# Routing and token gather by tile of 128 tokens, the first tile under the output projection, in a two-layer transformer with a mixture of experts

**Profile.** The page is one execution under the profiler, slowest core; times in us unless marked ns, Lnnn a source line. Parts: engine busy times, 40 slices in busy tenths (PEclk is TensorE's granted clock), DMA queues, the critical chain, the costliest instruction groups (busy, mean ns, idle before and its releaser), DMA issues.

```text
span 804.7 us, 8401 instructions
## 1 busy us (share of the span) xinstructions
PE 738.4 (92%) x3226; PEld 368.3 (46%) x3226; DVE 222.3 (28%) x733; ACT 138.7 (17%) x383; POOL 39.3 (5%) x50
## 2 busy tenths in 40 slices
PE   7999995999999988988999999995999999988985
PEld 4447543533333332334988866543533333332331
DVE  0248435211011110104011489436211011110104
ACT  0228400210010100000002178401210010100000
POOL 0100000000000000001300043000000000000000
PEclk9999995999999999999999999997999999999998
DMA  8992147089999999999925230047079999999981
GB/s 331 411 367 88 38 186 299 1 336 428 429 424 428 428 428 427 429 366 391 355 110 209 68 141 2 14 196 314 0 324 430 427 426 428 430 428 427 426 364 67
DMA packets 26600, 237.80 MB, mean 295 GB/s; under 512 B 2256, under 2 KB 4608, under 8 KB 13888
## 3 DMA queue, kind: packets, MB, share of 16 engines
q1 hardware_dynamic: 25344, 232.86, 70.4%
q0 software_dynamic: 1216, 4.38, 1.4%
HBM read 236.18 MB, written 1.05 MB: 295 GB/s over the span
## 4 chain that ended last, share of the span: by engine, by line
PE 72%; DMA 16%; DVE 8%; issue 3%; ACT 1%; ACTq 0%; DVEq 0%; SPq 0%
PE bank L810 32%; DMA weight_slots<-in_moe_w 15%; PE bank L739 7%; PE bank L993 5%; PE bank L821 5%; PE bank L794 4%; PE bank L933 4%; PE bank L901 2%; PE bank L1013 2%; DVE work L1321 2%; DVE work L1700 2%; PE bank L1032 1%; PE bank L1044 1%; PE bank L1080 1%; DVE x_tok L1353 1%
## 5 line engine op out<-in xcount | busy, mean ns | idle before, releaser
L810 PE MATMUL bank<-weight_slots,work 128*64 128x512 f32 x1056 | 300.7, 604 | 10.2 <-DMA weight_slots<-in_moe_w 7.8
L810 PE MATMUL bank<-work 128*64 128x512 f32 x480 | 172.5, 602 | 11.6 <-DMA weight_slots<-in_moe_w 10.4
L810 PEld LDWEIGHTS bank<-weight_slots,work 128*64 128x64 f32 x1056 | 97.4, 139 | 159.0 <-issue 159.0
L1151 ACT ACTIVATE work<-bank 128x512 f32<-128x512 f32 (+3 forms) x108 | 50.3, 486 | 316.8 <-PE bank L848 164.0
L810 PEld LDWEIGHTS bank<-work 128*64 128x64 f32 x480 | 52.6, 138 | 86.6 <-issue 85.0
L1509 DVE TENSOR_TENSOR work<-work,bank 128x512 f32<-128x512 f32 x16 | 11.0, 688 | 236.8 <-PE bank L810 236.8
L821 PE MATMUL bank<-work 128*128 128x512 f32 x128 | 61.5, 606 | 0.0
L739 PE MATMUL bank<-weight_slots,work 128*128 128x512 f32 x128 | 57.2, 597 | 0.0
L993 PE MATMUL bank<-xT,weight_slots 128*128 128x256 f32 x192 | 43.6, 389 | 0.0
L1519 DVE COPY work<-bank 128x512 f32<-128x512 f32 x16 | 11.1, 692 | 111.0 <-PE bank L810 111.0
L993 PEld LDWEIGHTS bank<-xT,weight_slots 128*128 128x128 f32 x192 | 37.5, 196 | 5.3
(11 more groups left out here) (168 smaller groups left out, 620.2 us busy)
## 6 DMA issues: line engine op xcount, KB each, us to landing
weight_slots<-in_moe_w SPq DMA_DIRECT2D x66, 2048.0 KB, 22.8
work<-in_moe_w SPq DMA_DIRECT2D x30, 2048.0 KB, 23.8
weight_slots<-in_nsa_w_in SPq DMA_DIRECT2D x4, 2048.0 KB, 16.4
weight_slots<-in_mla_w_o SPq DMA_DIRECT2D x2, 2048.0 KB, 31.7
weight_slots<-in_nsa_w_o SPq DMA_DIRECT2D x2, 2048.0 KB, 8.0
weight_slots<-in_mla_w_kvb SPq DMA_DIRECT2D x1, 2048.0 KB, 20.3
work<-in_ln POOLq DMA_DIRECT2D x4, 512.0 KB, 10.8
work<-in_ln SPq DMA_DIRECT2D x4, 512.0 KB, 4.5
```

The costliest lines, as they stand in the source:

```text
L810: ins = pe.matmul(out[CAP * x:CAP * (x + 1), :], src[:, k, CAP * x:CAP * (x + 1)], ws[x][:, k, cols], start=(k == 0), stop=(k == chunks - 1))
L1151: return act.activation(out, in_, ACT.Copy)
```

**Old kernel.**

| | before |
|---|---|
| time, median of 3 | 807.41 us (806.44 to 807.73) |
| time of the profiled execution | 806.55 us |
| span in its profile | 804.7 us |
| TensorE busy | 738.4 us (92%) |
| VectorE busy | 222.3 us (28%) |
| ScalarE busy | 138.7 us (17%) |
| GpSimd busy | 39.3 us (5%) |
| mean granted TensorE clock | 0.968 |
| moved by DMA | 237.80 MB, 295 GB/s over the span |
| chain of waits, by kind | TensorE 72%, DMA 16%, VectorE 8%, issue 3% |

**Reference program.**

```python
x = layer_norm(DN_ALPHA * x + mixer(x), ln1_g[i], ln1_b[i])
y = hier_moe(x, ...); x = layer_norm(DN_ALPHA * x + y, ln2_g[i], ln2_b[i])

def hier_moe(x, wg, bg, we, be, w1, w3, w2):       # 4 groups of 4 experts, D 1024, FF 512
    pg = softmax(xt @ wg + bg); g_top = argmax(pg); pg_top = pg[g_top]
    le = (einsum('nd,gde->nge', xt, we) + be)[g_top]
    top_v, top_i = top_k(softmax(le), 2)
    top_v = top_v / sum(top_v)
    expert_id = g_top * 4 + top_i
    gate = sum(one_hot(expert_id, 16) * top_v * pg_top)
    for e in range(16):
        y = y + gate[:, e:e + 1] * ((silu(xt @ w1[e]) * (xt @ w3[e])) @ w2[e])
```

**Patch.** The output projection of the second tile is interleaved with transposes, logits and lists of the first tile. Routing runs per tile: VectorE's sorted maxima (`max`, `max_index`) give the group and the two experts; a matmul with `tri` and one with `before` (how many entries lie in lower experts) give list positions within the tile. `xs` becomes two lists of 256, one per tile; an expert's inputs are joined in `xe` by two copies, the second at the number kept from the first tile. The first pair's inputs are taken from the gather's banks in four parts. In the NSA layer, values and gates come ahead of the queries, with the loads reordered, and the constants are loaded in three parts, the last for the NSA layer alone.

```diff
     def experts(l):
-        plan.add(f"logitsT{l}", 0)
-        plan.add(f"logits{l}", 1)
-        plan.add(f"count{l}", 2)
-        plan.add(f"position{l}", 3)
-        for k in range(KD):
-            plan.add(f"gather{l}{k}", k % 4)
+        for n, b in (("logitsT", 0), ("logits", 1), ("list", 0), ("place", 1)):
+            plan.add(f"{n}{l}0", b)
+        for q in range(4):
+            plan.add(f"gather{l}0{q}", 4 + q)
+        for n, b in (("logitsT", 0), ("logits", 3), ("list", 2), ("place", 1)):
+            plan.add(f"{n}{l}1", b)
+        for q, b in enumerate((0, 3, 2, 1)):
+            plan.add(f"gather{l}1{q}", b)
...
-NSA_SLOTS = {"q0": (3, "nq1"), "q1": (4, "nq3"), "c": (5, "vc"), "phi_kw": (0, "kw"), "vwg": (1, "vwg1"), "s": (2, "vs"),
+NSA_SLOTS = {"vwg": (3, "vwg1"), "q0": (4, "nq1"), "q1": (5, "nq3"), "c": (0, "vc"), "phi_kw": (1, "kw"), "s": (2, "vs"),
              "w_o0": (3, "nsa_y3"), "w_o1": (4, "nsa_y3")}
-EXPERT_RING = ((0, 1, 2, 3, 6, 7, 4, 5, 8), (5, 1, 0, 2, 6, 7, 3, 4, 8))
+EXPERT_RING = ((0, 1, 2, 3, 6, 7, 4, 5, 8), (5, 0, 1, 2, 6, 7, 3, 4, 8))
...
+        const = sb("const", C_KEPT)
...
-        xe_f = e.take(KD * 2 * CAP)
-        xe = xe_f.rearrange("p (k c) -> p k c", k=KD)
+        xe_f = e.take(KD * 4 * CAP)
+        xe = xe_f.rearrange("p (x k c) -> p x k c", x=2, k=KD)
         scatT_f = [e.take(NT * P) for _ in range(2)]
-        pick_f = e.take(NT * ENTRIES)
-        pick = pick_f.rearrange("p (t j) -> p t j", t=NT)
+        pick_f = e.take(2 * FF)
+        pick = pick_f[:, 0:NT * S].rearrange("p (t j) -> p t j", t=NT)
...
+            load("nsa_vwg", view("nsa_vwg", KVC + NGATE, KD), n_in[:, :, H * HD + 5 * KVC:])
...
+            pool.dma_start(const[:, :], a["const"][:, 0:C_KEPT]).then_inc(const_loaded, 16)
+            pool.dma_start(m_const, a["const"][:, C_MASK:C_MLA_END]).then_inc(const_loaded, 16)
...
+            pool.dma_start(n_const, a["const"][:, C_CB:C_END]).then_inc(nsa_loaded, 16)
...
-            def rest_of_projection(kind):
-                project(kind, 0, 0, (6, 7))
-                for t, half in ((0, 1), (1, 0), (1, 1)):
-                    project(kind, t, half, range(KD))
-            def experts(l, xname):
-                pe.wait_ge(router_loaded, 32 * (l + 1))
-                nm = f"logitsT{l}"
+            def routed_tile_logitsT(l, xname, t):
+                nm = f"logitsT{l}{t}"
                 may_fill(pe, nm)
                 tiles = P // NRP
                 for k in range(KD):
                     c = k % tiles
                     if c == 0:
-                        for t in range(NT):
-                            drained(pe, f"{xname}{2 * t + k // tiles}")
-                    ins = pe.matmul(bk(nm)[c * NRP:(c + 1) * NRP, 0:S], rw[:, k, :], xT[:, k, :],
+                        drained(pe, f"{xname}{2 * t + k // tiles}")
+                    ins = pe.matmul(bk(nm)[c * NRP:(c + 1) * NRP, 0:P], rw[:, k, :], xT[:, k, t * P:(t + 1) * P],
                                     start=(k < tiles), stop=(k >= KD - tiles))
                 fill(ins, nm)
-                drained(pe, nm)
-                may_fill(pe, f"logits{l}")
-                for u in range(NT):
-                    ins = pe.matmul(bk(f"logits{l}")[:, u * NRP:(u + 1) * NRP], lgT[:, u * P:(u + 1) * P], stacked_ident,
-                                    start=True, stop=True)
-                fill(ins, f"logits{l}")
-                pe.wait_ge(consts_set, 2)
-                pe.wait_ge(member_ready, l + 1)
-                may_fill(pe, f"count{l}")
-                for t in range(NT):
-                    ins = pe.matmul(bk(f"count{l}")[0:NE, 0:P], member[:, t, :], ones[:, :], start=(t == 0), stop=(t == NT - 1))
-                fill(ins, f"count{l}")
-                may_fill(pe, f"position{l}")
-                pos = bk(f"position{l}")
-                pe.matmul(pos[:, 0:NE], tri, member[:, 0, :], start=True, stop=True)
-                pe.matmul(pos[:, NE:2 * NE], ones[:, :], member[:, 0, :], start=True, stop=False)
-                pe.matmul(pos[:, NE:2 * NE], tri, member[:, 1, :], start=False, stop=True)
-                drained(pe, f"count{l}")
-                fill(pe.matmul(pos[:, 2 * NE:3 * NE], count_rows[0:NE, :], tri[0:NE, 0:NE], start=True, stop=True), f"position{l}")
-                for q in range(2):
-                    for t in range(NT):
-                        pe.wait_ge(pick_ready, NT * l + t + 1)
-                        for k in range(4 * q, 4 * q + 4):
-                            nm = f"gather{l}{k}"
-                            if t == 0:
-                                may_fill(pe, nm)
-                            ins = pe.matmul(bk(nm)[:, :], x_tok[:, t, k::KD], pick[:, t, :], start=(t == 0), stop=(t == NT - 1))
-                            if t == NT - 1:
-                                fill(ins, nm)
-                pe.wait_ge(over_ready, l + 1)
-                may_fill(pe, f"overflow{l}")
-                fill(pe.matmul(bk(f"overflow{l}")[:, 0:NT * NE], ones[:, :], over.rearrange("p t c -> p (t c)"),
-                               start=True, stop=True), f"overflow{l}")
-                alpha_x(l, 1, (0,))
-                def two_experts(out, src, names, chunks, cols_all, cols):
+            def tile_logits(l, t):
+                drained(pe, f"logitsT{l}{t}")
+                may_fill(pe, f"logits{l}{t}")
+                fill(pe.matmul(bk(f"logits{l}{t}")[:, 0:NRP], lgT[:, t * P:(t + 1) * P], stacked_ident, start=True, stop=True),
+                     f"logits{l}{t}")
+            def list_positions(l, t):
+                nm = f"list{l}{t}"
+                may_fill(pe, nm)
+                pe.wait_ge(member_ready, NT * l + t + 1)
+                pe.matmul(bk(nm)[:, 0:NE], tri, member[:, t, :], start=True, stop=False)
+                pe.wait_ge(before_ready, NT * l + t + 1)
+                fill(pe.matmul(bk(nm)[:, 0:NE], ones[:, :], before[:, t, :], start=False, stop=True), nm)
+            def expert_positions(l, t):
+                nm = f"place{l}{t}"
+                may_fill(pe, nm)
+                pe.matmul(bk(nm)[:, 0:NE], tri, member[:, t, :], start=True, stop=(t == 0))
+                if t:
+                    pe.matmul(bk(nm)[:, 0:NE], ones[:, :], member[:, 0, :], start=False, stop=True)
+                fill(pe.matmul(bk(nm)[:, NE:3 * NE], ones[:, :], member_before[:, t, :], start=True, stop=True), nm)
+            def gather(l, t):
+                pe.wait_ge(pick_ready, NT * l + t + 1)
+                for q in range(4):
+                    nm = f"gather{l}{t}{q}"
+                    may_fill(pe, nm)
+                    for k in (2 * q, 2 * q + 1):
+                        ins = pe.matmul(bk(nm)[:, (k % 2) * S:(k % 2 + 1) * S], x_tok[:, t, k::KD], pick[:, t, :],
+                                        start=True, stop=True)
+                    fill(ins, nm)
+            def rest_of_projection(kind, l, xname):
+                project(kind, 0, 0, (6, 7))
+                project(kind, 0, 1, range(KD))
+                project(kind, 1, 0, range(KD))
+                tile_transposes(xname, 2 * l, 0)
+                project(kind, 1, 1, (0, 1))
+                pe.wait_ge(router_loaded, 32 * (l + 1))
+                routed_tile_logitsT(l, xname, 0)
+                project(kind, 1, 1, (2,))
+                tile_logits(l, 0)
+                project(kind, 1, 1, (3, 4, 5))
+                pe.wait_ge(consts_set, 3)
+                list_positions(l, 0)
+                project(kind, 1, 1, (6, 7))
+            def experts(l, xname):
+                expert_positions(l, 0)
+                gather(l, 0)
+                tile_transposes(xname, 2 * l, 1)
+                alpha_x(l, 0, (0,))
+                routed_tile_logitsT(l, xname, 1)
+                alpha_x(l, 0, (1,))
+                tile_logits(l, 1)
+                alpha_x(l, 1)
+                list_positions(l, 1)
+                expert_positions(l, 1)
+                gather(l, 1)
...
+                        if parts and k % 2 == 0:
+                            pe.wait_ge(parts[k // 2], l + 1)
...
+                    if p:
+                        for x in range(2):
+                            pe.wait_ge(xe_ready[x], (PAIRS - 1) * l + p)
+                    fill(two_experts(bk(h1), inputs, [f"w1.{l}.{p}.{x}" for x in range(2)], KD, FF, slice(0, FF),
+                                     () if p else first_pair_ready), h1)
...
-                        alpha_x(l, 1, (1,))
+                        pe.wait_ge(over_ready, l + 1)
+                        may_fill(pe, f"overflow{l}")
+                        fill(pe.matmul(bk(f"overflow{l}")[:, 0:NT * NE], ones[:, :], over.rearrange("p t c -> p (t c)"),
+                                       start=True, stop=True), f"overflow{l}")
...
-            rest_of_projection("mla")
-            tile_transposes("x1T", 0, 0)
-            alpha_x(0, 0)
-            tile_transposes("x1T", 0, 1)
```

(271 more changed lines are left out.)

210 lines of the change are left out of this document (83 added, 127 removed).

**After the run.** Change in run time: -3.5%.

| | before | after |
|---|---|---|
| time, median of 4 | 807.26 us | 779.09 us |
| ratio, 95% interval | | 0.9653, 0.9632 to 0.9675 |
| time of the profiled execution | 806.55 us | 778.45 us |
| span in its profile | 804.7 us | 776.3 us |
| TensorE busy | 738.4 us | 722.5 us |

The account below looks back on a forecast made before the run. Weight transfers were taken to set the expert stage's pace once the first product frees slots. An earlier first product saves 12 us per layer, 24 in all, constants perhaps 1, NSA about cancelling: 783 us, range 777 to 792.

Parts of the forecast that it names:

- The stage moves as a block: Expert stage: bringing the first pair's first product forward shortens the layer equally; other TensorE savings in the stage bring nothing.
- The path from the old end of the projection to the experts: From the projection's old end at 118.95 to the experts' start: about 25.5 us instead of 37.6 per layer.
- longer projection: Output projection: the first tile's transposes, logits and list inside it lengthen it by an estimated 4.5 us.
- norm of tile 1 or the gather beneath it: After the projection: layer norm of tile 1, or the first gather beneath it, takes 5 to 6.5 us.
- transposes, logits, routing and picks of one tile: Before the second gather: an estimated 9.5 us for one tile, where both took 14.7.
- second gather: Before the experts: a quarter of the former columns times rows, 4 to 5.5 us.
- step from the gather to the first product: Before the experts: no copy of the whole list any more, 1 us at most.
- 12 us per layer: Path from projection to experts: 12 us saved in each layer, 24 us in all.
- The second layer is built alike: Second layer, experts beginning at 579.52 before: the same 12 us saving as in the first.
- The NSA reordering: NSA layer: about cancels; whole-width queries save some 2 us, but stream copies of 2.30 us lose their cover.
- The smaller first load of constants: Constants' first load: being smaller, it gives perhaps 1 us.
- The rival: Expert stage: late window copies stall TensorE in all 16 pairs, 32 us against 25, about 815 us; slower given 0.03.

**Why the prediction was right, and where it was off.**

The forecast was 783 us, between 777 and 792; the kernel took 779.1 where it had taken 807.3.

Main cause: each layer's expert stage is a stream of weight transfers that begins in earnest when the first pair's first product frees two slots, and the change brought that product forward. The stream ran at share 1.00 for 192 us in both kernels, at 422 GB/s before and 424 after; its first reload came 15.1 us earlier in the first layer and 26.5 us earlier in the second, and the whole span is 28.4 us shorter. That it is this, and not the 16 us of TensorE work that the change took away, was shown by adding the same 12 matmuls per layer (5.7 to 6.1 us) at two places in the changed kernel: ahead of the first pair the kernel took 791.1 us, 13.4 us more by the ratios to before; ahead of the fifth pair it took 778.8 us, no difference that can be told from the changed kernel's 779.1. There TensorE's waits for weights fell from 18.2 to 10.7 us, which swallowed 7.5 of the 12.2 us added; in the first layer the rest was covered by a higher granted clock (1.00 and not 0.98), which the edit did not aim at, and in the second the stage took 1.9 us longer.

The Trainium skill, in "DMA: Bandwidth & Descriptors", section "Where 436 GB/s comes from", gives 435 GB/s as the ceiling of the ports into the core's memory and about 358 for reads from HBM on each core. The stream here ran at 424 GB/s over the stage and at 425 to 430 in stretches of 20 us, so on this one core it stays under the first number and goes beyond the second; the measurement decides.

Point by point:

- "The stage moves as a block": right. First reload 15.1 us earlier, end of the stage 14.9 earlier.
- The path from the old end of the projection to the experts, forecast at 25.5 us instead of 37.6: it took 22.6 in the first layer. The terms: longer projection, 4.5 forecast, its end measured 3.4 later (3.0 for the tile's work inside it, 0.4 from a later start); norm of tile 1 or the gather beneath it, 5 to 6.5, measured 4.7, because the 4.17 us gather fitted beneath it; transposes, logits, routing and picks of one tile, 9.5, measured 9.0; second gather 4 to 5.5, measured 5.43; step from the gather to the first product, up to 1, measured 0, since the first pair's inputs are copied from the banks while the gather still runs. All terms but the gather's, which lay high in its range, came out below their middle, and the sum "12 us per layer" came out as 15.1 and 13.7. These are the mis-sized terms of the prediction, and together they make its error of 4 us. "The second layer is built alike" holds for the kernel's text but not for its times: the old path took 37.6 us in the first layer and 36.0 in the second, so there was less to gain.
- The NSA reordering "about cancels", some 2 us saved by whole-width queries against 2.30 us of copies that nothing covers any more: in time, yes, but in part by luck. With the old order put back the kernel took 778.5 us, a ratio of 0.9664 against 0.9653, and the intervals overlap. In the trace the new order lost 2.3 us against the old one by the attention's end. The copies cost what was forecast: TensorE waits 2.54 us. The term that was mis-sized is the queries. At full clock the two banks took 14.8 us by tile (7.38 for each) and 13.9 in whole width (a third of the 41.60 us for six banks), so 0.9 us was saved and not 2. The first matmuls behind the layer norm ran at a low clock in either order (6.46 us and not 4.33 for the values and gates, 9.59 and not 7.38 for the queries), so that moved from one to the other at the same price of about 2.1 us. The time came out equal because the second expert stage of the profiled executions took 194.3 us with the old order and 192.2 with the new one, with a granted clock of 0.91 in its last stretch with the old order and 1.00 with the new. No step of the prediction had this gain of 1.9 us, and no run shows what decides where the clock falls.
- The smaller first load of constants, "perhaps 1 us": no gain. The last stretch of the first projection began at 96.81 us, where it had begun at 96.42.
- The rival, two dependent window copies per expert that stall every pair, about 815 us: they did not. A pair's period was 25.14 us before (172.87 to 198.01) and 25.14 after (157.80 to 182.94). The copies added about 6 us to ScalarE and 3 us to VectorE in each expert stage, and TensorE's waits for weights stayed at 18.2 us.

What in the change did it? With the first tile's routing put behind the projection, and the rest as changed, the kernel took 792.2 us, 14.3 us more: so the overlap of the first tile with the projection is worth about half of the gain. Part of that comes through the first tile's gather, which then took 6.31 us and not 4.17 and ended 1.6 us after the layer norm of the second tile, and not before it. The rest of the gain goes with the work left on the path, the gather above all, which went from 15.65 to 5.43 us. In the kernel before, with the gather's matmuls on the first 256 of the 512 entries alone (the others left out) and nothing else changed, the gather went from 15.65 to 9.46 us, the first reload came 6.2 us earlier, and the kernel took 12.2 us less by the ratio. The two figures come from different kernels, so they need not add up to the whole. The sorted maxima matter less: routing of one tile took 2.85 us in the changed kernel (from 130.93 to 133.78) and 3.9 for both tiles with the old chain (from 128.90 to 132.84). No run put the old chain back by itself, or the step from the gather to the first product (2.5 us before, 0 after), so their shares are read from the traces alone.

**What to carry to other kernels.**

Where transfers go through a ring of slots, find the instruction that frees the first slot: while the transfers set the stage's pace, time taken away ahead of it is gained whole, and work added well behind it may cost little or nothing. A stage that waits for a norm or a chain of small operations should be split by tile so that the first tile's chain, and the matmuls that follow it, lie beneath work that runs anyway. Count the latency of the chain on the engine that waits as well as on the one that computes: TensorE, having stood idle, came back at a lower clock here (a mean of 0.82 over the stretch with the 3.07 us wait, where it had been 0.99).

**What the runs showed of the hardware.**

- The same 16 gather records took 4.17 us at a granted clock of 1.00, 5.43 us where TensorE had just been partly idle and the clock was 0.71 to 0.73, and 6.31 us after a wait of 3.07 us with the first tile behind the projection. A clock of 1.00 is the 2.4 GHz level, and a mean below it is a mix of the two levels, 2.4 and 1.2 GHz.

```profile
122.50:126.70 4.20, 4.19 (x18) 3.89 (x17) 3.99 (x8) 1.79 (x3) 0.99 (x1) 1.00 0.83 254
136.00:141.50 5.50, 5.41 (x18) 4.62 (x18) 1.70 (x7) 1.63 (x6) 0.00 (x0) 0.71 0.52 220
```

- Halving the columns of the gather's matmuls did not halve their time: at full clock the gather took 0.26 us a record for 256 columns, where other products of 256 columns took 0.216 (192 records in 41.44 us) and gather records of 512 took 0.49 with part of them at the low clock. The loads of its strided weights took 335 ns each, and those of contiguous weights of the same size 190 ns. No run changed the stride alone, so that this is the reason is not shown:

```profile
L810 PEld LDWEIGHTS bank<-work,x_tok 128*128 128x128 f32 x32 | 8.5, 335 | 1.6 <-DVE work L1492 1.0
L743 PEld LDWEIGHTS bank<-x_tok,const 128*128 128x128 f32 x8 | 1.3, 190 | 0.7 <-issue 0.7
```

- In an expert stage TensorE's waits for weights, 2.7 us each at the longest in the changed kernel, were followed in some cases by falls of the granted clock to a mean of 0.91 over 18 to 20 us. A fall while the transfers still ran did not lengthen the stage; one behind the last wait for weights went with a stage about 2 us longer (194.0 to 194.5 us in ten stages, 192.2 to 193.0 in the four whose last stretch was at 1.00). Which wait brought the fall differed between kernels of the same order of work, and no run set it on purpose.
